# First LayerNorm, router and expert selection of a two-layer decoder rebuilt: transposes of the centred rows, an fp32 router, the affine part on GpSimd, gathers in a new order

### What is the reference?

```python
def _layer_norm(x, g, b):
    mu = jnp.mean(xf, axis=-1, keepdims=True)
    var = jnp.mean(jnp.square(xf - mu), axis=-1, keepdims=True)
    return (xf - mu) * lax.rsqrt(var + LN_EPS) * g + b

def _moe(x, router_w, router_b, w_gate, w_up, w_down):
    t = x.reshape(b * s, d)                                  # 256 x 1024
    scores = jax.nn.sigmoid(t @ router_w)                    # 16 experts
    biased = (scores + router_b).reshape(-1, 4, 4)           # 4 groups of 4
    best = argmax(sum of the two largest of each group)      # one group per token
    idx = the top two experts inside that group
    wts = sel / jnp.sum(sel, axis=-1, keepdims=True)         # sel: their scores
    for e in range(16):
        h = jax.nn.silu(t @ w_gate[e]) * (t @ w_up[e])
        y = y + combine[:, e:e + 1] * (h @ w_down[e])

for l in range(2):
    h = _token_mixer(x, ...)
    x = _layer_norm(ALPHA * x + h, ln1_g[l], ln1_b[l])
    h = _moe(x, ...)
    x = _layer_norm(ALPHA * x + h, ln2_g[l], ln2_b[l])
```

### Which lines change?

1. The inverse root of the variance is one power (-0.5) on GpSimd in place of Ln and Exp on ScalarE. VectorE only centres and scales x; GpSimd then multiplies by the gain and adds the bias in four passes over 128x1024 elements.
2. TensorE transposes the centred rows. ScalarE copies them out of PSUM with gain and bias as per-partition scale and bias (`lgk`, `lbk`, two more small loads and transposed with the convolution's weights). The router is 16 fp32 matmuls straight into token rows, with no high and low parts and no turning back.
3. `xh` and `xl` are copied in x's own order, with strides taken in the matmuls' operands instead (`every`). `xl` is made after the first selection matrix, and the weights of the chosen experts and the overflow flag behind it.
4. The first four gathers use four pairs of PSUM banks, high parts of the first two ahead of the low parts. The first expert waits for the first two copies to `xg` and then, halfway, for the others.
5. The low splits of units 0, 1 and 2 stand right behind the centring, that of unit 3 behind the weights; ScalarE makes high parts 0 and 1 ahead of the router and 2 and 3 around it.

```diff
-                norm_scale(1)
-                for c in range(SPLIT):
+                for c in range(2):
                     hi(c, 0)
-                turn_parts(xth, "x1t")
+                core("x1t")
+                act.wait_ge(core_read["v"], lay * READS["v"] + READ_AT["v"]["conv_w"])
+                for k in range(KD):
+                    ins = fn(xturn[:, k, :], pc[:, k // 2, (k % 2) * T:(k % 2) * T + T], ACT.Identity, scale=lgk[:, k:k + 1],
+                             bias=lbk[:, k:k + 1])
+                    A.do(ins) if k < KD - 1 else read(ins, "x1t")
+                hi(2, 0)
+                core("router")
+                read(fn(scores[:].rearrange("p t e -> p (t e)"), pc[:, 0, 0:TT * NE], ACT.Sigmoid), "router")
+                hi(3, 0)
                 need("x_ready", 1, 2)
-                give(fn(xh[:].rearrange("p t (i k q) -> p (t i) k q", i=2, k=4), interleaved(x[:]), ACT.Copy), "xh_ready")
-                need("logits")
-                give(fn(scores[:], scores[:], ACT.Sigmoid), "score_out")
+                give(fn(xh[:], x[:], ACT.Copy), "xh_ready")
...
-                pool.wait_ge(s["x_ready"], 2 * lay + 1)
+                pool.wait_ge(s["ln_var"], lay * 2 + 1)
+                nc.gpsimd.tensor_tensor(rstd[:, 0:2], rstd[:, 0:2], nhalf[:, 0:2], ALU.pow).then_inc(s["ln_rstd"], 1)
+                pool.wait_ge(core_done, lay * NCORE + CORE_AT["x1t"])
+                pool.wait_ge(ln_in, 64 * lay + 32)
+                for t in range(TT):
+                    nc.gpsimd.tensor_tensor(x[:, t, :], x[:, t, :], lng1, ALU.mult).then_inc(affine, 1)
+                pool.wait_ge(affine, 3 * lay + 1)
+                nc.gpsimd.tensor_tensor(x[:, 0, :], x[:, 0, :], lnb1, ALU.add).then_inc(affine, 1)
+                pool.wait_ge(affine, 3 * lay + 3)
+                nc.gpsimd.tensor_tensor(x[:, 1, :], x[:, 1, :], lnb1, ALU.add).then_inc(s["x_ready"], 1)
                 for half in (slice(0, P), slice(P + 4, 2 * P + 4)):
                     nc.gpsimd.tensor_copy(turner[:, :, half], mcast(eye, 2)).then_inc(turner_in, 1)
...
-                turned("x1t", x, "x_ready", 1, 2)
-                both_parts("x1t")
-                thin("router", rwhl, NE)
-                thin_turned("routert", rout_t, NE)
+                core("x1t")
+                for t in range(TT):
+                    need("centered", t + 1, TT)
+                    for v in range(KD):
+                        last = turn(pc[:, v // 2, (v % 2) * T + t * P:(v % 2) * T + t * P + P], x[:, t, v * P:(v + 1) * P])
+                last.then_inc(core_done, 1)
+                core("router")
+                for t in range(TT):
+                    for k in range(KD):
+                        last = mm(pc[:, 0, t * NE:(t + 1) * NE], xturn[:, k, t * P:(t + 1) * P], rw[:, k, :],
+                                  start=(k == 0), stop=(k == KD - 1))
+                last.then_inc(core_done, 1)
...
-                    for m in range(GROUP):
-                        if m >= 2:
-                            pe.wait_ge(se["xg_ready"], n0 + m - 1)
-                        gather(0, m, 2 * (m % 2))
+                    if opens:
+                        pe.wait_ge(core_read["v"], lay * READS["v"] + READ_AT["v"]["pos"])
+                        places = [pc[:, 0:2, :], pc[:, 2:4, :], pb[:, 0:2, :], pb[:, 2:4, :]]
+                        pe.wait_ge(s["xh_ready"], lay + 1)
+                        for m in range(2):
+                            gather_part(0, m, places[m], 0)
+                        pe.wait_ge(s["xl_ready"], lay + 1)
+                        for m in range(2):
+                            gather_part(0, m, places[m], 1).then_inc(se["gathered"], 1)
+                        for b in range(2):
+                            pe.wait_ge(block_read[b], (lay + 1) * (NBLK // 2) + 1)
+                        gather(0, 2, places[2])
+                        pe.wait_ge(core_read["v"], lay * READS["v"] + READ_AT["v"]["most"])
+                        gather(0, 3, places[3])
...
-                layer_norm(1, lng1, lnb1)
-                for c in range(2):
+                norm_stats(1)
+                V.settle()
+                for t in range(TT):
+                    V.do(v.bn_aggr(mv[:, t, :], stats[:, t, :]))
+                V.settle()
+                give(ts(rstd[:, 0:2], mv[:, 0:2, 1], 1e-5, None, ALU.add), "ln_var", 1, 2)
+                dve.wait_ge(s["ln_rstd"], lay * 2 + 1)
+                for t in range(TT):
+                    give(ts(x[:, t, :], x[:, t, :], mv[:, t, 0:1], rstd[:, t:t + 1], ALU.subtract, ALU.mult), "centered", t + 1, TT)
+                for c in range(3):
                     lo(c, lay * PASSES * PASS_UNITS)
-                turn_parts(xtl, xth, "x1t")
-                need("xh_ready")
-                V.do(tt(xl[:].rearrange("p t (i k q) -> p (t i) k q", i=2, k=4), interleaved(x[:]),
-                        xh[:].bitcast(F32).rearrange("p t (i k q) -> p (t i) k q", i=2, k=4), ALU.subtract))
-                lo(2, lay * PASSES * PASS_UNITS)
-                thin_out("router", rout_t, NE)
-                for c in range(3, SPLIT):
-                    lo(c, lay * PASSES * PASS_UNITS)
-                core("routert")
-                read(cp(scores[:].rearrange("p t e -> p (t e)"), pc[:, 0, 0:TT * NE]), "routert")
-                V.settle()
-                V.tell(s["logits"])
-                need("score_out")
+                dve.wait_ge(core_read["a"], lay * READS["a"] + READ_AT["a"]["router"])
                 V.do(tt(biased[:], scores[:], mcast(rb, TT), ALU.add))
...
                     choose(0)
+                    if fresh:
+                        need("xh_ready")
+                        give(tt(xl[:], x[:], xh[:].bitcast(F32), ALU.subtract), "xl_ready")
+                        weights()
+                        lo(3, u0)
                     weigh(0)
```

More of the change, by code:

```diff
@@ L74 @@
          ("vn0", "a", (0, 1)), ("state", "a", (0, 1)), ("ks", "v", (0, 1)), ("vn1", "a", (0, 1)),
-         ("gout", "va", ALL), ("gyt", "va", ALL), ("mta", "va", (0, 1)), ("mtb", "va", (2, 3)), ("x1t", "va", ALL), ("router", "v", (0,)), ("routert", "v", (0,)),
-         ("pos", "v", (0,))])
+         ("gout", "va", ALL), ("gyt", "va", ALL), ("mta", "va", (0, 1)), ("mtb", "va", (2, 3)), ("x1t", "a", ALL), ("router", "a", (0,)),
+         ("pos", "v", (0,)), ("most", "v", ())])
 NCORE = len(CORE)
-TURNS = ["xt", "ryt", "hyt", "gyt", "mt", "x1t"]
+TURNS = ["xt", "ryt", "hyt", "gyt", "mt"]
 CORE_AT = {name: i + 1 for i, (name, _, _) in enumerate(CORE)}
@@ L107, in constants @@
         "c_decay": decay.astype(f),
-        "c_iota": np.broadcast_to(np.arange(P, dtype=f) % SLOTS, (P, P)).copy(),
+        "c_iota": np.broadcast_to(1 + np.arange(P, dtype=f) % SLOTS, (P, P)).copy(),
         "c_invf": np.broadcast_to(invf, (P, HK // 2)).copy(), "c_tie": tie,
@@ L136, in build_decoder @@
         lbl, omlbl = sb("lbl", [P, H]), sb("omlbl", [P, H])
-        rwhl, rb = sb("rwhl", [P, KD, 2 * NE], F32R), sb("rb", [P, NE])
+        rw, rb = sb("rw", [P, KD, NE]), sb("rb", [P, NE])
+        lgkb = sb("lgkb", [P, 2 * KD])
+        lgk, lbk = lgkb[:, 0:KD], lgkb[:, KD:2 * KD]
+        nhalf = sb("nhalf", [P, 2])
+        room = sb("room", [P, 104])
         stats, mv = sb("stats", [P, 8, 12]), sb("mv", [P, 8, 2])
@@ L185, in build_decoder @@
         rqk = merged
+        xturn = merged[:].rearrange("p t d -> p (t d)").rearrange("p (k t) -> p k t", t=T)
         state = xi
@@ L252, in build_decoder @@
         ln_in = sem("ln_in")
+        affine = sem("affine")
         raw_in = [sem(f"raw_in{i}") for i in range(RING)]
@@ L274, in build_decoder, with every @@
         out_done = sem("out_done")
-        def interleaved(ap):
-            return ap.rearrange("p t (i q k) -> p (t i) k q", i=2, k=4)
+        def every(size, step, k):
+            return slice(size * (k // step) + k % step, size * (k // step) + size, step)
         mcast = lambda ap, n: ap[:, None, :].to_broadcast([P, n, ap.shape[-1]])
@@ L401, in _ @@
                 pool.sem_inc(held["pool"], 1)
-                pool.dma_start(convraw[:], conv_w[lay].rearrange("j (c p) -> (j c) p", p=P)).then_inc(params_in, 16)
+                pool.dma_start(convraw[0:64, :], conv_w[lay].rearrange("j (c p) -> (j c) p", p=P)).then_inc(params_in, 16)
+                for i, src in enumerate((ln1_g, ln1_b)):
+                    pool.dma_start(convraw[64 + KD * i:64 + KD * i + KD, :], src[lay].rearrange("(k p) -> k p", p=P)).then_inc(params_in, 16)
                 pool.dma_start(wba[:], w_in[lay, :, C_GB:C_GB + 8].rearrange("(k p) n -> p k n", p=P)).then_inc(params_in, 16)
@@ L563, in _ @@
                 core("conv_w")
-                pe.wait_ge(params_in, 80 * lay + 80)
+                pe.wait_ge(params_in, 112 * lay + 112)
                 pe.sem_inc(held["pe"], 1)
-                turn(pc[:, 0, 0:64], convraw[:, :], 64).then_inc(core_done, 1)
```

(106 more changed lines are left out.)

21 lines of the change are left out of this document (6 added, 15 removed).

### Where does the old version spend its time?

How to read it: one execution, slowest core, us unless ns; L and a number is a source line. 1 busy time by engine, 2 the same in 40 slices (tenths; PEclk the granted TensorE clock), 3 DMA queues, 4 the chain that set the end, 5 groups by cost and what they waited for, 6 DMA issues and landing times.

```text
span 1716.9 us, 22061 instructions
## 1 busy us (share of the span) xinstructions
PE 1492.1 (87%) x7971; PEld 1270.6 (74%) x7971; DVE 1195.4 (70%) x1219; ACT 977.6 (57%) x848; POOL 36.6 (2%) x51
## 2 busy tenths in 40 slices
PE   3998999899994888998769899998999758988985
PEld 3977889788873777776568688897888657777764
DVE  4658766565557698898655677665656568898895
ACT  2574444534533887887536636435435348887873
POOL 2000000000001000000010000000000010000000
PEclk8999999999996999999979999999999969999998
DMA  7444334344425699999465353444344338999992
GB/s 226 152 143 153 123 123 154 124 137 148 153 83 237 246 340 352 339 357 352 165 202 161 111 159 116 151 133 150 129 147 154 151 119 338 349 340 357 349 348 75
DMA packets 101531, 349.66 MB, mean 204 GB/s; under 512 B 7640, under 2 KB 8288, under 8 KB 76832
## 3 DMA queue, kind: packets, MB, share of 16 engines
q1 hardware_dynamic: 98560, 339.03, 56.2%
q0 software_dynamic: 2848, 9.05, 2.1%
HBM read 347.01 MB, written 1.05 MB: 203 GB/s over the span
## 4 chain that ended last, share of the span: by engine, by line
PE 51%; DVE 19%; issue 16%; ACT 11%; DMA 1%; SPq 0%; PEld 0%; DVEq 0%; PEldq 0%; ACTq 0%
DVE wlo L1753 8%; PE pb L507 8%; PE pb L509 8%; PE pb L508 8%; ACT whi L1171 4%; PE pb L516 3%; PE pb L518 3%; PE pb L519 2%; PE pc L850 2%; ACT whi_m L933 2%; PE pc L852 2%; DVE wlo_m L1348 2%; PE pc L546 2%; PE pc L554 1%; PE pc L536 1%
## 5 line engine op out<-in xcount | busy, mean ns | idle before, releaser
L1348 DVE TENSOR_TENSOR wlo_m<-raw,whi_m 128x2048 fp32r<-128x2048 f32 x128 | 295.6, 2311 | 328.3 <-ACT whi_m L933 323.7
L933 ACT ACTIVATE whi_m<-raw 128x2048 fp32r<-128x2048 f32 x128 | 244.2, 1911 | 449.2 <-PE pb L509 343.2
L1753 DVE TENSOR_TENSOR wlo<-raw,whi 128x2048 fp32r<-128x2048 f32 x128 | 293.1, 2291 | 60.3 <-ACT whi L1171 60.3
L1171 ACT ACTIVATE whi<-raw 128x2048 fp32r<-128x2048 f32 x128 | 243.5, 1907 | 30.2 <-PE pc L852 30.2
L507 PE MATMUL pb<-whi_m,xth 128*128 128x512 f32 x576 | 232.5, 404 | 9.5 <-DVE wlo_m L1348 9.5
L508 PE MATMUL pb<-wlo_m,xth 128*128 128x512 f32 x576 | 225.8, 392 | 0.0
L509 PE MATMUL pb<-whi_m,xtl 128*128 128x512 f32 x576 | 225.6, 392 | 0.0
L785 PE MATMUL pc<-whi,xg 128*128 128x512 f32 x512 | 203.0, 396 | 23.1 <-DVE wlo L1753 20.7
L786 PE MATMUL pc<-wlo,xg 128*128 128x512 f32 x512 | 199.6, 390 | 0.0
L1753 DVE TENSOR_TENSOR wlo<-more,whi 128x2048 fp32r<-128x2048 f32 x64 | 143.8, 2285 | 20.8 <-ACT whi L1171 20.8
L785 PEld LDWEIGHTS pc<-whi,xg 128*128 128x128 f32 x512 | 96.0, 188 | 55.4 <-DVE wlo L1753 33.4
(11 more groups left out here) (361 smaller groups left out, 2533.9 us busy)
## 6 DMA issues: line engine op xcount, KB each, us to landing
raw<-in_w_in SPq DMA_DIRECT2D x96, 1024.0 KB, 5.6
raw<-in_moe_w_gate SPq DMA_DIRECT2D x64, 1024.0 KB, 6.4
raw<-in_moe_w_up SPq DMA_DIRECT2D x64, 1024.0 KB, 5.1
more<-in_moe_w_down SPq DMA_DIRECT2D x64, 1024.0 KB, 6.6
raw<-in_w_branch SPq DMA_DIRECT2D x24, 1024.0 KB, 5.0
raw<-in_w_out SPq DMA_DIRECT2D x8, 1024.0 KB, 5.0
mbias<-in_merge_b POOLq DMA_DIRECT2D x12, 256.0 KB, 4.3
x<-in_x SPq DMA_DIRECT2D x1, 1024.0 KB, 5.7
```

What stands on the lines that cost most here:

```text
L933: A.do(fn(whi_m[:, u % 2], raw[:, u % RAW], ACT.Copy), mix_hi, lay * MIX_UNITS + u + 1)
L1171: A.do(fn(whi[:, c % SPLIT], ring(c), ACT.Copy), split_hi, base + c + 1)
L1348: V.do(tt(wlo_m[:, u % 2], raw[:, u % RAW], whi_m[:, u % 2].bitcast(F32), ALU.subtract), mix_lo, lay * MIX_UNITS + u + 1)
L1753: V.do(tt(wlo[:, c % SPLIT], ring(c), whi[:, c % SPLIT].bitcast(F32), ALU.subtract), split_lo, base + c + 1 + RING)
```

### How long did it take before?

| | before |
|---|---|
| median of 3 runs | 1719.92 us |
| the profiled execution: time, span | 1718.67 us, 1716.9 us |
| mean granted TensorE clock | 0.953 |
| busy share: PE, DVE, ACT, POOL | 87%, 70%, 57%, 2% |
| chain that ended last: PE, DVE, issue, ACT, DMA | 51%, 19%, 16%, 11%, 1% |
| HBM read | 347.01 MB |
| serial stretch in layer 1, layer 2 | 518.5 to 562.6 us, 1364.9 to 1409.0 us |

### What did the forecast say?

The prediction took the chain of waits between the mixer's last matmul and the first expert matmul as the limit, no engine being full; 2 x 13 = 26 us off 1719.9 gave 1694 us, range 1686 to 1706.

### What happened to the run time?

Change in run time: -0.68%.

| | before | after |
|---|---|---|
| median | 1720.04 us (4 runs) | 1709.35 us (4 runs, 1706.46 to 1710.47) |
| ratio, 95% interval | | 0.9932 [0.9913, 0.9951] |
| the profiled execution: time, span | 1718.67, 1716.9 us | 1710.41, 1708.7 us |
| mean granted clock | 0.953 | 0.952 |
| busy us: PE, DVE, ACT, POOL | 1492.1, 1195.4, 977.6, 36.6 | 1526.9, 1181.8, 969.1, 60.2 |

A forecast was written before the change was run, and what follows sets the result against it.

The forecast's parts named there:

- the forecast's sum: Whole kernel: 13 us saved in each of two layers, 26 us off 1719.9 us, giving 1694 us.
- the way from it to the first gather: Selection behind the sigmoid: 7.5 us as before, less about 2 us for moved weights; sigmoid at 534, gathering near 541.
- the gathers up to the first expert matmul: Behind the selection: four gathers of 1.7 us, 1.2 us of waiting saved, about 0.5 us added; first expert matmul near 548.5.
- 1 us had been set aside for GpSimd: Stretch before the first expert matmul: 14 us saved, of which 13 were counted because of GpSimd's load.
- the factor of two layers: Whole kernel: the 13 us saved in the stretch before the first expert matmul counted twice, 26 us.
- chain of waits: Mixer's last matmul to first expert matmul, 44.1 us a layer: no engine is full, so waits are the limit.
- the steps up to the sigmoid: Centring until 523.7, transposes until 525.5, scaled copies until 528.7, router matmuls until about 534; sigmoid 12 us earlier.
- the eight scaled copies: Between transposes and router matmuls: about 3.2 us, until 528.7.
- the router: Before the sigmoid: 16 small fp32 matmuls, 3.5 us at full and 7 us at half clock, until about 534.
- a question of when x is ready: GpSimd's four passes at 2 to 3 us each: x ready at 534 to 538, casts ended by 543, costing 0 to 3 us.
- a far case of eight microseconds a pass: GpSimd and VectorE shut each other out, four passes of 8 us, gathering after 560, about 1730 us; slower had chance 0.03.
- the lead: Expert stream behind the serial stretch: keeps its work and starts earlier by what the stretch loses.

### Why the forecast had the right sign and 2.4 times the size

**The main cause of the gain.** The change shortens the serial stretch between the mixer's last matmul and the first expert matmul by 7.8 us in each layer (44.1 to 36.3 us), because the router's sigmoid comes 8.9 us earlier (537.4 instead of 546.3 us; 8.7 us counted from the mixer's end). The transposes now start from the centred rows at 523.1 us instead of 526.5, and 16 fp32 matmuls straight into token rows replace the parts, the copies and the turning back. Behind the sigmoid 0.9 us are lost again. The sum 2 x 7.8 = 15.6 us would be 1704 us; 10.7 us arrived.

**Where the forecast's sum failed.** It was 2 x 13 us, 13 for the stretch of each layer. The stretch gave 7.8. Against the steps as they were forecast in layer 1, the sigmoid came 3.4 us late, the way from it to the first gather took 9.4 us instead of 7, and the gathers up to the first expert matmul 7.8 instead of 7.5; only 1 us had been set aside for GpSimd. And the factor of two layers held no term for what is lost behind the stretch.

**The limit was read rightly.** The forecast held that no engine is full in this stretch, that its chain of waits is the price, and that the expert stream behind it starts earlier with its work unchanged. From the third expert on, both kernels take 18.0 us an expert.

**First miss: the steps up to the sigmoid were priced too short.** The forecast put the sigmoid at 534; it came at 537.4. The transposes ended at 526.4 instead of 525.5, the eight scaled copies took 3.75 us instead of 3.2, and the router 7.0 us. For it a value between the full and the half clock had been put in, and the row shows the half clock alone: granted clock 0.50 (1.2 GHz) from 530.3 us on. No run shows the router at the full clock, for which the forecast had put 3.5 us. With 29 dummy matmuls in the idle times the clock was full for the transposes and at half for the router all the same, and the kernel took 1709.3 us, as without them. In that kernel the sigmoid came 1.6 us earlier and the first selection matrix only 0.4 us: how early the sigmoid is counts little as long as GpSimd's passes run beside the selection.

**Second miss: GpSimd's passes were taken for a question of when x is ready.** They made x ready at 539.5, later than the 534 to 538 of the forecast, and as a wait for x that cost nothing, as x's high part was there at 541.4 and the first selection matrix only at 546.5. What cost was that VectorE's operations on two SBUF inputs wait while GpSimd works: the 32-element addition behind the sigmoid took 1.94 us (1.56 in layer 2) instead of 0.19, at the head of the selection. With the four passes on VectorE, which has room for their 4.8 us (in the changed kernel it is idle from 528.2 to 532.1 and from 534.9 to 537.6), sigmoid to selection matrix fell from 7.94 and 7.56 to 5.89 us, and the kernel from 1709.4 to 1703.9 us, of which 3.4 us lie in the two serial stretches. The Trainium skill, SBUF — State Buffer, section Who interferes with whom, says that a VectorE instruction with two SBUF inputs contends with a GpSimd instruction that reads SBUF, that the ports they share are an exclusive lock, and that the order of issue decides who blocks; by that, the addition ends with GpSimd's pass. The trace agrees: the one ends at 539.55, the other at 539.50, and in layer 2 at 1382.80 and 1382.75. The forecast had this interference only as a far case of eight microseconds a pass; in its small form it was the likely case. The kernel before already had a sign of it: GpSimd's 128x256 casts took 2.4 us each beside VectorE's splits, and about 0.4 us each in the changed kernel, where they stand away from the splits.

**Third miss: the lead was taken to last.** The forecast multiplied the gain at the first expert matmul by two layers and went straight to the end. But over the first two experts 1.9 us were lost in layer 1 and 2.8 in layer 2. Part is the change's own: the gathers now read x as stationary operand at every fourth element, and such a weight load takes 332 ns where it took 192 (median). In the kernel with the two small loads issued later, which keeps the strided gathers, the first two experts ran at the full clock and took 35.0 us against 34.4 before, so 0.6 us hang on the loads. With contiguous gathers and full clock they took 34.4 again. The rest, 1.3 to 2.2 us, goes with stretches at half clock that the one profile of the kernel before doesn't have there: granted clock 0.95 and 0.91 against 1.00. Why the clock fell there in some executions and not in others is open. With the gathers made contiguous (channels of x then meet the wrong rows of the weights, at the same work) the kernel took 1702.3 us instead of 1709.4; its stages show 4.7 us of these 7.1 at the gathers and the first experts, and the other part lies where no gather runs and wasn't traced to a cause. The Trainium skill, SBUF — State Buffer, says in section Door 1: The DMA port swizzle, in the note on cachelines, that a 16-byte line needs at least two hits for full bandwidth and that each access that crosses to a new line pays. Every fourth fp32 element lies on a new line, and the trace agrees, with 332 against 192 ns. It agrees at a step of two elements as well, with two hits on a line: the 256 loads of `gs` that the change made so take 196 ns where they took 192 (median). The same note gives 4 fp32 as what one can stride for free; taken as a step of four elements, that isn't what the loads show.

**Fourth miss: the two small loads were left out of the sum.** They stand ahead of GpSimd's copies at the layer's start and push these into VectorE's first two weight splits, which took 5.62 us instead of 4.49 in layer 2. With the loads issued behind the copies the splits took 4.49 again and the next step came 1.0 us sooner; the time, 1706.1 us with a spread of 6.7, neither shows nor denies it. The stage between the layers grew by 2.3 us in all; 1.3 of them stay unexplained.

**Put together.** With the affine part on VectorE, contiguous gathers and late loads the kernel took 1697.0 us, 22 us below the kernel before. That lies near the 1694 us of the forecast, but not by its steps: the stretch was 11.1 and 11.4 us shorter than before and not 13, the router still took 7.0 us at half clock, and the contiguous gathers read the wrong channels, so this is a measure of the stride's price and no kernel to use. Between the changed kernel and this one lie a busy neighbour on VectorE's path, a stride in the weight loads, two loads in the wrong place, and a part that differs with the clock from execution to execution.

### What carries over to other kernels?

Work given to GpSimd is not free for being on an idle engine: look for VectorE's two-input operations that will run beside it, above all tiny ones at the head of a chain, and give GpSimd its passes where VectorE is idle. A stride moved out of a copy into the stationary operand is paid at each weight load; compare the load's duration in the trace with and without it. And when a stage is to start earlier, follow the lead to the first point where both kernels keep the same pace, before multiplying it by the number of layers.

### What did the runs show of the hardware?

- A GpSimd pass over 128x1024 fp32 with two inputs took 2.35 us undisturbed and 3.4 to 3.8 and 4.4 us beside VectorE's splits (changed kernel); VectorE does the same in 1.22 us.
- A weight load of 128 fp32r columns at every fourth element took 332 ns (median) at the full clock and about as long at half clock, a contiguous one 192 ns and 330 ns; at every second element it took 196 ns at the full clock (`gs` and `us`, 512 loads). So the stride costs much only at the full clock. In return the copies of 128x2048 elements without it took 1.90 us on ScalarE (`xh`) and 2.28 us on VectorE (`xl`), where the interleaved ones had taken 3.90 and 3.82 us.
- Four executions of the kernel with the late loads took 1703.65 to 1710.39 us. In the five profiles with strided gathers, the first two experts took 35.0 us at a granted clock of 1.00, 36.3 to 36.5 us at 0.95 and 37.1 to 37.2 us at 0.91: this part of the spread follows the clock.
- Dummy fp32 matmuls of 128 columns in the gaps kept the full clock over the transposes (1.97 us instead of 3.29) and not over the router's matmuls of 16 columns behind them.
